# Issue of late weight reads moved from GpSimd to SyncE, with new unit times, in an eight-core decoder layer

### What is the reference?

```python
def _swiglu(x, w_gate, w_up, w_down):
    return (jax.nn.silu(x @ w_gate) * (x @ w_up)) @ w_down
...
def _mixer(h, buf_a, buf_b, h0, p):
    u = h @ p['w_in']                                     # (B, T, D_IN)
...
    a_b, a_c, a_x, b_x, b_gate, g_a, g_b = jnp.split(u, idx, axis=-1)
    conv_a, new_buf_a = _causal_dwconv(a_c * a_x, buf_a, p['conv_a_w'])
    y_a = (a_b * conv_a) @ p['w_out_a']
    conv_b, new_buf_b = _causal_dwconv(b_x, buf_b, p['conv_b_w'])
    conv_b = conv_b + p['conv_b_b']
    rg, h_last = _rglru(conv_b, h0, p['w_rg_r'], p['b_rg_r'], p['w_rg_i'], p['b_rg_i'], p['rg_lambda'])
    y_b = (jax.nn.gelu(b_gate, approximate=True) * rg) @ p['w_out_b']
    merged = jax.nn.sigmoid(g_a) * y_a + jax.nn.sigmoid(g_b) * y_b
    return merged @ p['w_o'], new_buf_a, new_buf_b, h_last

def _layer(x, buf_a, buf_b, h0, p):
    x = x + 0.5 * _rmsnorm(_swiglu(_rmsnorm(x, p['g_ffn1_pre']), ...), p['g_ffn1_post'])
    m, nba, nbb, hl = _mixer(_rmsnorm(x, p['g_mix_pre']), buf_a, buf_b, h0, p)
    x = x + _rmsnorm(m, p['g_mix_post'])
    x = x + 0.5 * _rmsnorm(_swiglu(_rmsnorm(x, p['g_ffn2_pre']), ...), p['g_ffn2_post'])
    return x, nba, nbb, hl
```

### What does the change do?

The tables of unit times and the class offsets have new numbers. Reads of the bf16 copy and write-backs are marked. Once the order of all engines is found, the marked reads whose planned start lies behind that of the last write-back are taken out of GpSimd's order and put into SyncE's, by the rank in which the scheduler picked them; each then signals on a semaphore of its slot's own for this queue.

```diff
--- before.py
+++ after.py
@@ -57,127 +57,127 @@
 LAGS = [
-     165.1, -32.66, -42.72, -334.5, 128.28, 739.43, -59.92, -39.12, -7.44, -481.51, -22.87, -485.17, -132.25, -28.82, 255.75, 171.25,
...
+     -76.2, 200.29, 58.33, -535.53, 69.48, 1084.09, -74.19, 11.57, -252.05, -467.52, -107.92, -698.96, -305.57, -216.3, 337.85, 38.66,
...
 STARTS = [
     [
-     -772.42, -426.85, 1157.71, 247.54, 2383.75, 537.87, -218.67, 1771.84, -110.07, -686.49, 399.61, 1490.29, 498.41, 593.67, -1001.8, 5.52,
...
+     -792.87, 719.9, 22.31, 809.48, 1201.27, -252.07, -782.78, 1652.63, 104.54, 55.88, -188.24, 594.45, -152.44, 718.98, -254.3, -1264.07,
...
@@ -255,13 +255,13 @@
     return list(zip(STARTS[g], ENDS[g], LOADS[g]))
 
 
-CLASSES = {"first": (0, -254.74),
-           "load": (0, 96.85),
-           "out": (0, -39.18),
-           "post": (1, -47.52),
-           "pre": (1, -99.13),
-           "weights": (2, -19.73),
-           "work": (0, 54.75)}
+CLASSES = {"first": (0, -276.23),
+           "load": (0, 83.08),
+           "out": (0, -44.87),
+           "post": (1, -54.44),
+           "pre": (1, -148.92),
+           "weights": (2, -28.23),
+           "work": (0, 84.37)}
 
 
 def _fm(w, cols):
@@ -338,7 +338,7 @@
 
 class Op:
     __slots__ = ("idx", "eng", "fn", "deps", "dur", "kind", "semkey", "tbl", "issue", "users", "nwait",
-                 "ready", "start", "end", "pos", "count", "prio", "key", "allocs", "tiles", "xfer", "cast", "need", "tag", "line")
+                 "ready", "start", "end", "pos", "count", "prio", "key", "allocs", "tiles", "xfer", "cast", "need", "tag", "line", "hw")
 
     def __init__(self, idx, eng, fn, deps, dur, kind, prio):
         self.idx = idx
@@ -412,7 +412,7 @@
         self._track(o, reads, writes)
         return o.idx
 
-    def dma(self, eng, fn, reads, writes, nbytes, cast=False, stall=None, line=False):
+    def dma(self, eng, fn, reads, writes, nbytes, cast=False, stall=None, line=False, hw=False):
 
 
         o = Op(len(self.ops), eng, fn, set(), 0.0, "d", self.prio)
@@ -421,6 +421,7 @@
         o.xfer = 8 * (nbytes / 128 / DMA_RATE + (stall if stall is not None else 0.085 if cast else 0.055))
         o.cast = int(cast)
         o.line = line
+        o.hw = hw
         o.issue = 0.55 if eng == "pool" else 0.43
         self.ops.append(o)
         if not any(isinstance(k, V) for k in writes):
@@ -577,6 +578,13 @@
             queues[q].pop(0)[0].end = t + DMA_LAT
         self.makespan = max(o.end for o in ops)
         self.busy = {e: sum(o.dur for o in order[e]) for e in self.ENGS}
+        rank = {o: k for k, o in enumerate(picked)}
+        written = max(o.start for o in order["sp"] if o.kind == "d" and o.hw)
+        moved = [o for o in order["pool"] if o.kind == "d" and o.hw and o.start > written]
+        for o in moved:
+            o.semkey = "h" + o.semkey[1:]
+        order["sp"] = sorted(order["sp"] + moved, key=rank.get)
+        order["pool"] = [o for o in order["pool"] if o not in moved]
         self.order = order
         for e in self.ENGS:
             pos = 0
@@ -680,6 +688,7 @@
             return V(pspool, lambda i: P[:, i, :])
 
         semnames = ["pe", "act", "dve", "pool", "sp"] + [f"w{i}" for i in range(NW)] + [f"sw{i}" for i in range(NSWSEM)] + \
+                   [f"h{i}" for i in range(NW)] + \
                    [f"io{i}" for i in range(NIOSEM)]
         sems = {n: ctx.enter_context(nc.semaphore(n)) for n in semnames}
 
@@ -788,10 +797,10 @@
             src = wall if cast else wsc
             S.dma("pool", lambda e: e.dma_start(out=v[0:n](), in_=rows(src, off, n)),
                   ([R_xs(STREAMS[0], 0)] if u >= HEAD else []) if g == 0 else [("wl", g - 1, min(u + 40, NUNITS - 1))] if cast else [("wsc", u)], [v, ("wl", g, u)],
-                  n * 128 * (4 if cast else 2), cast=cast, line=STRICT)
+                  n * 128 * (4 if cast else 2), cast=cast, line=STRICT, hw=not cast)
             if g == 0 and not KEEP_F32[u]:
                 S.dma("sp", lambda e: e.dma_start(out=rows(wsc, off, n), in_=v[0:n]()),
-                      [v], [("wsc", u)], n * 128 * 2, stall=-0.053)
+                      [v], [("wsc", u)], n * 128 * 2, stall=-0.053, hw=True)
             return v
 
         def wv(v, off, c):
```

### What did one profiled run look like?

One profiled execution on the slowest core, in us unless ns is written; L12 is line 12 of the kernel. 1 busy time (PEld: TensorE's weight loads), 2 busy tenths in 40 slices (PEclk: granted clock), 3 DMA queues, 4 the chain that ended last, 5 costly groups with the idle time before them and its releaser, 6 DMA issues.

```text
span 1535.5 us, 27118 instructions; the slowest of 8 cores (1530.7 to 1535.5 us)
## 1 busy us (share of the span) xinstructions
PE 1520.1 (99%) x8846; PEld 856.5 (56%) x8846; DVE 798.4 (52%) x1563; ACT 764.4 (50%) x1294; POOL 231.4 (15%) x441
## 2 busy tenths in 40 slices
PE   8999999999999999999999999999999999999998
PEld 5555555555555555555555555555555555555556
DVE  6422027886786665922236642056656895753124
ACT  4321146788854675612335431156767698552134
POOL 2011011101101111011101212121212121211120
PEclk9999999999999999999999999999999999999999
DMA  9699939876886686998976886565776455665463
GB/s 205 153 185 224 234 120 212 180 176 151 181 219 164 180 190 193 208 190 199 197 187 189 244 274 167 182 200 161 205 229 204 150 192 176 214 190 187 152 219 118
DMA packets 79898, 291.74 MB, mean 190 GB/s; under 512 B 8912, under 2 KB 9040, under 8 KB 79760
## 3 DMA queue, kind: packets, MB, share of 16 engines
q0 software_dynamic: 62480, 224.39, 59.5%
q1 hardware_dynamic: 17280, 65.61, 11.1%
HBM read 291.05 MB, written 61.30 MB: 229 GB/s over the span
## 4 chain that ended last, share of the span: by engine, by line
PE 95%; DMA 4%; issue 0%; POOL 0%; ACT 0%; DVEq 0%; DVE 0%; POOLq 0%; ACTq 0%; SPq 0%
PE P L726 95%; DMA wring<-wall 2%; DMA xs<-xin 1%; DMA wsc<-wring 1%; DMA wring<-wsc 0%; POOL wring L789 0%; ACT fp L740 0%; POOL xs L812 0%; DVEq L1286 0%; ACT qp L740 0%; DVE hy L744 0%; ACT big L740 0%; ACT hy L740 0%; POOLq L1280 0%; DVE big L744 0%
## 5 line engine op out<-in xcount | busy, mean ns | idle before, releaser
L726 PE MATMUL P<-hy,wring 128*128 128x416 bf16 (+2 forms) x6080 | 1089.7, 338 | 2.4 <-DMA wring<-wall 1.6
L726 PEld LDWEIGHTS P<-hy,wring 128*128 128x128 bf16 x6080 | 593.7, 98 | 474.1 <-issue 7.6
L740 ACT ACTIVATE fp<-P 128x416 f32<-128x416 f32 (+2 forms) x521 | 263.4, 514 | 600.9 <-PE P L726 579.1
L726 PE MATMUL P<-big,wring 128*128 128x416 bf16 (+3 forms) x2510 | 439.5, 331 | 1.0 <-DMA wring<-wsc 1.0
L744 DVE TENSOR_TENSOR big<-P,fp 128x416 bf16<-128x416 f32 (+1 forms) x255 | 148.6, 587 | 379.2 <-PE P L726 360.0
L726 PEld LDWEIGHTS P<-big,wring 128*128 128x128 bf16 x2510 | 241.5, 98 | 180.5 <-issue 1.8
L789 POOL DMA_DIRECT2D wring<-wsc x300 | 158.4, 528 | 802.0 <-PE P L726 770.4
L744 DVE TENSOR_TENSOR fp<-fp 128x416 f32<-128x416 f32 (+2 forms) x205 | 116.2, 570 | 176.6 <-ACT fp L740 170.2
L740 ACT ACT_TABLE_LOAD x119 | 152.7, 1283 | 35.6 <-PE P L726 31.7
L789 POOL DMA_DIRECT2D wring<-wall x127 | 67.4, 535 | 461.6 <-PE P L726 404.2
L758 DVE SCALAR_TENSOR_TENSOR fp<-P,par_sb,fp 128x416 f32<-128x416 f32 (+1 forms) x120 | 76.5, 644 | 5.8
(11 more groups left out here) (50 smaller groups left out, 435.9 us busy)
## 6 DMA issues: line engine op xcount, KB each, us to landing
wring<-wsc POOLq DMA_DIRECT2D x300, 512.0 KB, 4.9
wring<-wall POOLq DMA_DIRECT2D x109, 512.0 KB, 10.2
wsc<-wring SPq DMA_DIRECT2D x100, 512.0 KB, 8.6
yout<-big SPq DMA_DIRECT2D x6, 832.0 KB, 6.1
wring<-wall POOLq DMA_DIRECT2D x18, 256.0 KB, 5.6
xs<-xin SPq DMA_DIRECT2D x4, 832.0 KB, 7.9
xs<-xin POOLq DMA_DIRECT2D x7, 416.0 KB, 13.6
xs<-xin POOLq DMA_DIRECT2D x2, 832.0 KB, 35.4
```

The costliest lines, as they stand in the source:

```text
L726: ins = e.matmul(o, ev(lhs_list[k]), ev(rhs_list[k]), start=(start and k == 0), stop=(stop and k == nk - 1))
L740: return S.op("act", lambda e: e.activation(out=ev(out), in_=ev(in_), func=func, **kw), reads, writes, dur, tbl=TBL.get(func), prio=prio)
```

### How long did it take before?

| what | before |
| --- | --- |
| time, median of 3 runs | 1538.53 us |
| time of the profiled execution | 1537.04 us |
| its span on the slowest core (core 2) | 1535.5 us |
| spans of the eight cores | 1530.7 to 1535.5 us |
| busy TensorE / VectorE / ScalarE / GpSimd | 1520.1 / 798.4 / 764.4 / 231.4 us |
| chain that ended last, share of TensorE | 95% |
| software queue (q0) / hardware queue (q1) | 224.39 MB / 65.61 MB |
| read of the bf16 copy, issue to landing, median | 4.9 us (x300, 512 KB, GpSimd) |
| read of f32 weights with cast | 10.2 us (x109) |
| write-back of the copy | 8.6 us (x100, SyncE) |

### Did it help?

The kernel needs nearly the same time, 0.18% less.

After the change the kernel takes 1534.70 us (median of 18 runs) against 1537.86 us for the kernel before beside it (18 runs). The ratio, which leaves out a few disturbed runs of either kernel (up to 1614.88 us after and 1779.06 us before), is 0.9982, with a 95% interval of 0.9975 to 0.9989: some 2.8 us, or 0.18%, faster.

A forecast was written before the change was run, and what follows sets the result against it. The prediction took TensorE to bound the kernel nearly everywhere. From 1538.5 us it took up to 2.6 us for weight waits, plus or minus about 4 for the new order, giving 1537 us, range 1530 to 1546.

The forecast's parts named there:

- 4 us up or down for the new order: Head and tail above all: reordered vector and scalar work adds or takes small TensorE waits, plus or minus about 4 us.
- TensorE is the bound, and only idle time can be given back: Whole kernel: no matmul is removed, so a better order or faster transfer can return only idle time, 15.4 us in all.
- Weight waits are worth up to 2.6 us: Between head and tail: TensorE's waits for weights own 1.6 + 1.0 us at most, so up to 2.6 us comes off.
- A ring of eleven slots gives 31 us of lead, so a read a few microseconds quicker or slower changes nothing: Weight reads: eleven slots of 16 matmuls at 175 ns give about 31 us lead when one stream uses the weights.
- SyncE issues in order, and a store can hold the reads behind it: Three group changes: a late store or x load holds weight reads 15 us beyond the lead; 1583 us, over 2% slower, chance 0.04.
- The queue that carries a read does not matter: Reads of the bf16 copy moved to the hardware queue: free slots hold them back, not issue or transfer; no gain.

### Why was the prediction right, and where its steps failed?

The forecast was 1537 us with a range of 1530 to 1546, within 2%; the kernel takes 1534.7 us, 0.18% less than before (ratio 0.9982, 0.9975 to 0.9989). The range would also have held with no change at all, and its 4 us up or down for the new order were not worked out from anything, so the number says little for the mechanism: that it came out within 2.3 us, with one of its steps wrong, is partly luck.

The main cause of the outcome is that the new unit times put the weight reads where TensorE no longer waits for them. With the new times alone and every read left on GpSimd the kernel took 1534.96 us (ratio 0.9986, 0.9976 to 0.9996), and TensorE's idle time from 700 to 1500 us fell from 1.54 to 0.19 us in the mean of the cores. With the move of the issue to SyncE alone, in the old order, it took 1538.42 us (1.0006, 0.9996 to 1.0015). That late reads were the price of the old order is shown by halving the weight reads behind 430 us in it: 1532.89 us (0.9964, 0.9950 to 0.9977), and no idle time in 430 to 1100 us on any core. The new order of vector and scalar work shows no gain of its own: with half reads the new order took 1533.94 us, 1.05 us more than the old.

- *TensorE is the bound, and only idle time can be given back.* Right. Busy time of TensorE is 1520.1 and 1519.6 us; in the profiled executions the idle time from 25 to 1500 us fell by 1.4 us in the mean of the cores, and the mean span by 1.4 us.
- *Weight waits are worth up to 2.6 us.* Right in kind and close in size: 2.6 us was the slowest core's sum, its waits came down to 0.3 us, and its span fell by 2.2 us. The sum then took 1.5 us for it, from 1538.5 to 1537, and that was the mistake of size: on this core nearly all of it was given back. Of the 2.3 us by which the kernel came out under the forecast, 0.7 us is its starting point, 1538.53 us from three runs where eighteen give 1537.86. The term also came from one core: per core these waits were 0 to 2.9 us, and the slowest core is the one that collects them.
- *A ring of eleven slots gives 31 us of lead, so a read a few microseconds quicker or slower changes nothing.* This is the step that failed. Eleven slots do not give every read 31 us. In the old order a read on core 5 was issued at 1137.23 us, once TensorE had freed a slot for it, and TensorE ran out of other work at 1145.49 us: 8.26 us of lead. It took 9.72 us to land, and TensorE stood for 1.60 us. Just ahead of it two stores of 832 KB and a load of 384 KB had gone out. With those stores cut to 64 columns (one execution) the read landed after 4.8 us and the wait was gone on every core. Another read, near 960 to 964 us, had 5.4 us of lead and needed 6.2 to 6.5. And with all the weight reads behind 430 us halved, 1.8 us quicker in the median (3.0 us against 4.8 on core 5), the kernel took 5.5 us less. With the new times the reads near 1137 us still took 5.9 and 7.3 us, but TensorE had other units to work on; why the old order freed those slots so late was not traced.
- *SyncE issues in order, and a store can hold the reads behind it.* This was named as the way to 1583 us. The coupling is real but small: with the move alone, a read left 0.53 us behind a store that SyncE had issued first, at 1138.71 us, and landed after 9.21 us. It did not add up to a slowdown that can be told from nothing (ratio 1.0006, 0.9996 to 1.0015), and the 15 us at each group change did not come.
- *The queue that carries a read does not matter.* Right as far as the runs tell: from 830 us on, core 5, median from issue to landing is 4.5 us with the new times on GpSimd and 4.3 with SyncE (with the old times 4.6 and 4.5), and the two kernels with the new times differ by 0.26 us in their medians, inside both intervals.

The Trainium skill, page "DMA: Bandwidth & Descriptors", section "Issuing engine by pattern", calls the path by SyncE or ScalarE generally faster, and its specifications give a first byte after about 0.6 us against 1 us for GpSimd. The 0.2 us of these medians agrees in direction. By the fit of the same page of the Trainium skill for transfers issued by GpSimd, 2.0 us plus the bytes over 436e3 per us (section "Anatomy of one DMA — SWDGE (gpsimd) path"), an estimate for a read of 512 KB is 3.2 us and for 256 KB 2.6 us; the traces show 3.3 us as the shortest on core 5 of before, a median of 4.6 to 4.9, and 3.1 us for half reads. The figure of the Trainium skill is thus near what the quietest reads show; the late ones followed above took 6.2 to 9.7 us.

What stays open: which of the new times did it, as they were not taken apart, and why halving the reads gave more than the idle time of the profiled execution accounts for. From 430 to 700 us the new order idles as much as the old one, 0.28 us in the mean of both.

### What carries over to other kernels?

In a kernel like this one, where TensorE is 99% busy, a weight read costs time only where it lands behind its use: for each read that TensorE waited for, compare the distance from issue to use with the time from issue to landing, in the order as it is, not with what the buffer count would allow. Stores slow the reads beside them, so a read issued just behind a store wants more lead than the median landing time suggests (9.7 us here, and 4.8 for the same read with the stores cut). Read such waits on all cores, as the slowest one sets the time; and when a change has two parts, run each alone before crediting either.

### What did the runs show of the hardware?

- Landing time of equal reads spreads widely within one kernel: on core 5 of before, from 830 us on, 3.3 us at the least, 4.6 in the median and 13.8 at the most for 512 KB (the last line of the view of the tile wsc):

```profile
DMA to landing us min/median/max: 3.3/4.6/13.8
```

- Halving the weight reads behind 430 us shortened the write-backs too, which were not halved. On core 2 from 430 to 820 us, at 128 GB/s against 188, their median from issue to landing is 4.6 us against 7.9 before; up to 430 us, where nothing was halved, it is 9.6 us against 10.0.
- Stores delay a read issued behind them: the same read of 512 KB took 9.7 us behind stores of 832 KB and 4.8 us with the stores cut to 64 columns (core 5). A small read can be slow as well: with half reads in the new order one of 256 KB took 8.4 us (core 7), against a median of 3.6 us for the reads of the copy of that size that GpSimd issued.
